# Blocks 0 to 3 of the split activations move from 64 bytes past the weights' base to 0, 16, 32 and 48

## What was changed

Each of the 16 blocks of a set gets a place of its own: 1024 times its number plus a skew of 0, 16, 32, 48 bytes for blocks 0, 1, 2, 3, and of 64 bytes for blocks 4 to 15. The tensors `xhi` and `xlo` begin 64 bytes earlier and are 64 bytes longer, so blocks 4 to 15 and all other buffers stay where they were, and blocks 0 to 3 begin at 0, 16, 32 and 48 bytes past the weights' base in `xhi`, and 256 bytes later in `xlo`. All six sets have the same table. ScalarE and VectorE write two blocks with one instruction as before, now with the blocks 1040 bytes apart in the pairs (0, 1) and (2, 3). The order of the products and their operands' sizes are the same. `gate_row`, `gamma` and `beta`, which share memory with the two tensors, begin 64 bytes earlier.

```diff
+SKEW = [(0, 16, 32, 48, 64)] * 6
+
+def skew(n, kt):
+    return SKEW[n][min(kt, len(SKEW[n]) - 1)] // 4
+
+def block_of(x, n, kt):
+    first = S * kt + skew(n, kt)
+    return x[:, first:first + S]
+
+def blocks_of(x, n, b):
+    first, step = 2 * b * S + skew(n, 2 * b), S + skew(n, 2 * b + 1) - skew(n, 2 * b)
+    return x[:, first:first + 2 * step].rearrange("p (k t) -> p k t", k=2)[:, :, 0:S]
...
         at_shi = place[0]
-        place[0] += SHIFT
         at_xhi = place[0]
-        xhi = sb("xhi", [P, KT, S], F32R)
-        place[0] += APART
-        at_xlo = place[0]
-        xlo = sb("xlo", [P, KT, S], F32R)
+        xhi = sb("xhi", [P, KT * S + SHIFT // 4], F32R)
+        at_xlo = at_xhi + 4 * KT * S + APART
+        place[0] = at_xlo
+        xlo = sb("xlo", [P, KT * S + SHIFT // 4], F32R)
...
-                    act.activation(xhi[:, 2 * b:2 * b + 2].rearrange("p k t -> p (k t)"), ps[:, b], ACT.Copy)\
+                    act.activation(blocks_of(xhi, n, b), ps[:, b].rearrange("p (k t) -> p k t", k=2), ACT.Copy)\
...
-                                ins = pe.matmul(o, w[:, k, P * m:P * m + P], a[:, kt], start=begins and n == 0 and m % 2 == 0,
+                                ins = pe.matmul(o, w[:, k, P * m:P * m + P], a(kt), start=begins and n == 0 and m % 2 == 0,
...
-                                ins = pe.matmul(o, a[:, kt, P * m:P * m + P], w[:, k, :], start=begins and n == 0,
+                                ins = pe.matmul(o, a(kt)[:, P * m:P * m + P], w[:, k, :], start=begins and n == 0,
```

More of the change, by code:

```diff
@@ L502, in x_upper_modulated @@
                         act.wait_ge(odd_modulated, 4 * (n - 4) + b // 2 + 1)
-                    act.activation(xhi[:, 2 * b:2 * b + 2].rearrange("p k t -> p (k t)"), modulated[:, b % 2], ACT.Copy)\
+                    act.activation(blocks_of(xhi, n, b), modulated[:, b % 2].rearrange("p (k t) -> p k t", k=2), ACT.Copy)\
                        .then_inc(xhi_ready, 1)
@@ L883, in x_rest @@
                     dve.wait_ge(xhi_ready, 8 * n + b + 1)
-                    hi = xhi[:, 2 * b:2 * b + 2].rearrange("p k t -> p (k t)")
-                    lo = xlo[:, 2 * b:2 * b + 2].rearrange("p k t -> p (k t)")
-                    dve.tensor_tensor(lo, ps[:, b] if src is None else src[:, b % 2], hi.bitcast(F32), ALU.subtract)\
+                    full = ps[:, b] if src is None else src[:, b % 2]
+                    dve.tensor_tensor(blocks_of(xlo, n, b), full.rearrange("p (k t) -> p k t", k=2),
+                                      blocks_of(xhi, n, b).bitcast(F32), ALU.subtract)\
                        .then_inc(xlo_ready, 1)
@@ L1424, in transpose_rows, with tokens, blocks_in @@
                             ins.then_inc(xT_done, 1)
+            def tokens(n):
+                return (lambda kt: block_of(xhi, n, kt)), (lambda kt: block_of(xlo, n, kt))
+            def blocks_in(hi, lo):
+                return (lambda kt: hi[:, kt]), (lambda kt: lo[:, kt])
             def bank_pair(c, i=None, per=0):
@@ L1452, in product, with chunk @@
                                 o = ps[:, 2 * (c % 2) + m, 0:width]
-                                ins = pe.matmul(o, a[:, kt, P * m:P * m + P], w[:, k, :], start=begins and n == 0,
+                                ins = pe.matmul(o, a(kt)[:, P * m:P * m + P], w[:, k, :], start=begins and n == 0,
                                                 stop=ends and n == 2, skip_group_check=True)
                 ins.then_inc(weights_used, 1)
-            def chunk(g0, c, form, left=(xhi, xlo), tiles=4, k0=0, i=None, per=0, chunks=0, fresh=None, beside=None):
+            def chunk(g0, c, form, left, tiles=4, k0=0, i=None, per=0, chunks=0, fresh=None, beside=None):
                 bank_pair(c, i, chunks)
@@ L1509, in _ @@
             transpose_rows(0, mem_nat, mem_landed, (16, 16))
-            chunk(AT["k_mem"], CH["k_mem"], "T", fresh=0)
-            chunk(AT["v_mem"], CH["v_mem"], "N")
+            chunk(AT["k_mem"], CH["k_mem"], "T", tokens(0), fresh=0)
+            chunk(AT["v_mem"], CH["v_mem"], "N", tokens(0))
             pe.wait_ge(x_landed, 16)
@@ L1517, in _ @@
             for n in range(6):
-                product(g + n // 2, n % 2, c, "N", (xhi, xlo), 3 * n, min(3, KT - 3 * n), LATENT + IDX_DIM + IDX_HEADS, n == 0,
+                product(g + n // 2, n % 2, c, "N", tokens(1), 3 * n, min(3, KT - 3 * n), LATENT + IDX_DIM + IDX_HEADS, n == 0,
                         n == 5, fresh=1)
@@ L1523, in _ @@
                 for half in range(2):
-                    product(g + s, half, c, "T", (xhi, xlo), 4 * s + 2 * half, 2, 512, s == 0 and half == 0, s == 3 and half == 1)
+                    product(g + s, half, c, "T", tokens(1), 4 * s + 2 * half, 2, 512, s == 0 and half == 0, s == 3 and half == 1)
                 if s == 2:
@@ L1535, in _ @@
                     ins.then_inc(small_T, 1)
-            chunk(g + 4, c + 1, "T")
+            chunk(g + 4, c + 1, "T", tokens(1))
             g, c = AT["v_moba"], CH["v_moba"]
@@ L1553, in _ @@
                 for half in range(2):
-                    product(g + s, half, c + s // 4, "N", (xhi, xlo), 4 * (s % 4) + 2 * half, 2, 512, s % 4 == 0 and half == 0,
+                    product(g + s, half, c + s // 4, "N", tokens(1), 4 * (s % 4) + 2 * half, 2, 512, s % 4 == 0 and half == 0,
                             s % 4 == 3 and half == 1)
@@ L1558, in _ @@
                     bank_pair(CH[name] + half)
-                    product(AT[name], half, CH[name] + half, form, (ckhi, cklo), 0, 2, 512, True, True)
+                    product(AT[name], half, CH[name] + half, form, blocks_in(ckhi, cklo), 0, 2, 512, True, True)
             with pe.Fori(0, 3) as i:
                 for q in range(2):
-                    chunk(AT["qk"] + 4 * q, CH["qk"] + q, "T", i=i, per=8, chunks=1)
+                    chunk(AT["qk"] + 4 * q, CH["qk"] + q, "T", tokens(1), i=i, per=8, chunks=1)
             pe.wait_ge(idx_relu, IDX_HEADS)
@@ L1572, in _ @@
                     for n in range(4):
-                        product(g0 + 2 * q + n // 2, n % 2, c, "T", (xhi, xlo), 8 * (q % 2) + 2 * n, 2, 512, q % 2 == 0 and n == 0,
+                        product(g0 + 2 * q + n // 2, n % 2, c, "T", tokens(1), 8 * (q % 2) + 2 * n, 2, 512, q % 2 == 0 and n == 0,
                                 q % 2 == 1 and n == 3, i, 8)
@@ L1603, in _ @@
                     g, c = g0 + 8 * unit, c0 + 3 * unit
-                    chunk(g, c, "T", (ohi, olo), 2, 0, i, 16, 3)
-                    chunk(g + 2, c + 1, "T", i=i, per=16, chunks=3)
-                    chunk(g + 6, c + 2, "T", (ohi, olo), 2, 8, i, 16, 3)
+                    chunk(g, c, "T", blocks_in(ohi, olo), 2, 0, i, 16, 3)
+                    chunk(g + 2, c + 1, "T", tokens(1), i=i, per=16, chunks=3)
+                    chunk(g + 6, c + 2, "T", blocks_in(ohi, olo), 2, 8, i, 16, 3)
             wide("out1", 4, reads_of=(c0 + 10, c0 + 11))
@@ L1609, in _ @@
             transpose_rows(2, res, res_ready, (1, 2, 3))
-            chunk(AT["q_mem"], CH["q_mem"], "T", fresh=2)
+            chunk(AT["q_mem"], CH["q_mem"], "T", tokens(2), fresh=2)
             c = CH["q_mem"]
@@ L1640, in _ @@
                 for q in range(2):
-                    chunk(AT["up1"] + 4 * q, CH["up1"] + q, "T", i=i, per=8, chunks=1, fresh=3 if q == 0 else None)
+                    chunk(AT["up1"] + 4 * q, CH["up1"] + q, "T", tokens(3), i=i, per=8, chunks=1, fresh=3 if q == 0 else None)
             wide("down1", FC, (dhi, dlo[0]), (CH["up1"] + 2 * FC - 2, CH["up1"] + 2 * FC - 1))
@@ L1647, in _ @@
             for half in range(2):
[L1648 to L1652, removed]
+                product(g, half, c, "T", tokens(4), 8 * half, 8, P, half == 0, half == 1, fresh=4)
+            chunk(AT["lstm_q"], CH["lstm_q"], "T", tokens(4))
+            chunk(AT["lstm_k"], CH["lstm_k"], "T", tokens(4))
+            chunk(AT["lstm_v"], CH["lstm_v"], "N", tokens(4))
+            chunk(AT["lstm_v"] + 4, CH["lstm_v"] + 1, "N", tokens(4))
             def gate_columns():
@@ L1712, in _ @@
                 name, form = ("lstm_o", "T") if n < 2 else ("fourier", "N")
-                chunk(AT[name] + 4 * (n % 2), CH[name] + n % 2, form, beside=heads_beside(n))
+                chunk(AT[name] + 4 * (n % 2), CH[name] + n % 2, form, tokens(4), beside=heads_beside(n))
             def f_tokens(h):
@@ L1763, in _ @@
             for q in range(2):
-                chunk(AT["up2"] + 4 * q, CH["up2"] + q, "T", fresh=5 if q == 0 else None)
+                chunk(AT["up2"] + 4 * q, CH["up2"] + q, "T", tokens(5), fresh=5 if q == 0 else None)
             gate_rows(1)
@@ L1767, in _ @@
                 for q in range(2):
-                    chunk(AT["up2"] + 8 + 4 * q, CH["up2"] + 2 + q, "T", i=i, per=8, chunks=1)
+                    chunk(AT["up2"] + 8 + 4 * q, CH["up2"] + 2 + q, "T", tokens(5), i=i, per=8, chunks=1)
             pe.wait_ge(gate_ready, 2)
```

## The computation

```python
proj = x @ w_in                                   # first block: 2048 x 9552
merged = g_a * (o_a @ w_o_dsa) + g_b * (o_b @ w_o_moba)
x = layer_norm(ALPHA * x + merged @ w_out, ...)
q = x @ w_q;  k, v = split(mem @ w_kv)            # cross-attention to the memory
g, u = split(x @ w_ffn_in);  y = (silu(g) * u) @ w_ffn_out
...
p = modulate(rms_norm_2(x, norm1_w), shift1, scale1) @ w_in      # second block
x = x + gate1 * (mix @ w_out)
u = depthwise_conv_centred(modulate(rms_norm_2(x, norm2_w), shift2, scale2) @ w_up, ...)
x = x + gate2 * ((silu(a) * v) @ w_down)
```

## Where the time went without the edit

| | before |
|---|---|
| time, median of 3 runs | 2692.74 us (2692.53 to 2694.37) |
| profiled execution, its own time | 2693.34 us |
| profiled execution, span | 2691.7 us |
| granted TensorE clock, mean | 0.984 |
| TensorE busy (matmul) | 2588.6 us, 96%, 18094 instructions |
| TensorE weight load busy | 2416.8 us, 90% |
| VectorE busy | 1649.6 us, 61% |
| ScalarE busy | 1253.4 us, 47% |
| DMA | 579.04 MB, mean 215 GB/s |

### One profiled run, no edit

One profiled execution on the slowest core, in us unless ns is written; L12 is line 12 of the kernel. 1 busy time (PEld: TensorE's weight loads), 2 busy tenths in 40 slices (PEclk: granted clock), 3 DMA queues, 4 the chain that ended last, 5 costly groups with the idle time before them and its releaser, 6 DMA issues.

```text
span 2691.7 us, 46200 instructions
## 1 busy us (share of the span) xinstructions
PE 2588.6 (96%) x18094; PEld 2416.8 (90%) x18094; DVE 1649.6 (61%) x1911; ACT 1253.4 (47%) x1513; POOL 87.1 (3%) x141
## 2 busy tenths in 40 slices
PE   7999999999889999999999979999899999999997
PEld 7979999999779999999988868978799999997885
DVE  3555466456758777767777764555656565655555
ACT  3454465444454444444444454434445555554443
POOL 0000000000101000000000010000000000000000
PEclk9999999999999999999999989999899999999998
DMA  7445534557646888888877725425355555555552
GB/s 272 175 154 195 184 138 156 188 216 280 253 157 266 313 335 314 336 311 336 338 291 293 277 110 188 156 95 187 125 175 186 186 187 187 187 187 187 187 197 99
DMA packets 79993, 579.04 MB, mean 215 GB/s; under 512 B 8880, under 2 KB 9008, under 8 KB 9776
## 3 DMA queue, kind: packets, MB, share of 16 engines
q1 hardware_dynamic: 64208, 465.60, 47.0%
q0 software_dynamic: 14000, 101.46, 9.8%
q10 hardware_dynamic: 1712, 10.95, 1.1%
HBM read 575.87 MB, written 2.10 MB: 215 GB/s over the span
## 4 chain that ended last, share of the span: by engine, by line
PE 95%; DVE 2%; issue 1%; POOL 1%; ACT 1%; DMA 0%; DVEq 0%; ACTq 0%; POOLq 0%; SPq 0%
PE ps L1449 59%; PE ps L1488 25%; PE ps L1453 7%; POOL small L401 1%; PE ps L1686 0%; DVE res L1118 0%; PE ps L1422 0%; DMA mem_nat<-in_mem 0%; DVE xlo L886 0%; DVE xn L1147 0%; PE ps L1549 0%; PE ps L1720 0%; PE ps L1752 0%; PE ps L1731 0%; PE ps L1582 0%
## 5 line engine op out<-in xcount | busy, mean ns | idle before, releaser
L867 DVE TENSOR_TENSOR wlo<-raw,whi 128x1024 fp32r<-128x1024 f32 x876 | 1059.0, 1224 | 824.1 <-ACT whi L478 819.4
L478 ACT ACTIVATE whi<-raw 128x1024 fp32r<-128x1024 f32 x876 | 917.3, 1060 | 1072.2 <-PE ps L1449 646.9
L1449 PE MATMUL ps<-xhi,whi 128*128 128x256 f32 x4240 | 1191.1, 281 | 17.1 <-DVE wlo L867 8.2
L1449 PE MATMUL ps<-xhi,wlo 128*128 128x256 f32 x4240 | 1188.4, 280 | 0.0
L1449 PE MATMUL ps<-xlo,whi 128*128 128x256 f32 x4240 | 1187.7, 280 | 0.0
L1449 PEld LDWEIGHTS ps<-xhi,whi 128*128 128x128 f32 x4240 | 798.8, 188 | 18.8 <-issue 11.6
L1449 PEld LDWEIGHTS ps<-xlo,whi 128*128 128x128 f32 x4240 | 800.1, 189 | 0.4
L1449 PEld LDWEIGHTS ps<-xhi,wlo 128*128 128x128 f32 x4240 | 798.7, 188 | 0.0
L1488 PE MATMUL ps<-whi,dhi 128*128 128x512 f32 x704 | 217.7, 391 | 4.1 <-DVE conv L1368 4.1
L893 DVE SCALAR_TENSOR_TENSOR ada<-ada,cb 128x2048 f32<-128x2048 f32 x96 | 219.3, 2285 | 0.0
L1488 PE MATMUL ps<-wlo,dhi 128*128 128x512 f32 x704 | 217.7, 390 | 0.0
(11 more groups left out here) (256 smaller groups left out, 1771.7 us busy)
## 6 DMA issues: line engine op xcount, KB each, us to landing
raw<-in_stream SPq DMA_DIRECT2D x438, 1024.0 KB, 4.8
ada<-in_w_ada POOLq DMA_DIRECT2D x96, 1024.0 KB, 6.7
gamma<-in_ln_g ACTq DMA_DIRECT2D x3, 1024.0 KB, 7.0
beta<-in_ln_b ACTq DMA_DIRECT2D x3, 1024.0 KB, 11.0
mem_nat<-in_mem SPq DMA_DIRECT2D x2, 1024.0 KB, 7.6
res<-in_x SPq DMA_DIRECT2D x1, 2048.0 KB, 21.4
res<-in_x ACTq DMA_DIRECT2D x1, 2048.0 KB, 9.8
out<-xn SPq DMA_DIRECT2D x4, 512.0 KB, 2.7
```

The lines of the kernel that those rows point to most:

```text
L478: act.activation(whi[:, h % 4], raw[g % 4][:, 1024 * half:1024 * half + 1024], ACT.Copy)\
L867: dve.tensor_tensor(wlo[:, h % 4], raw[g % 4][:, 1024 * half:1024 * half + 1024], whi[:, h % 4].bitcast(F32), ALU.subtract).then_inc(lo_re ...
L1449: ins = pe.matmul(o, w[:, k, P * m:P * m + P], a[:, kt], start=begins and n == 0 and m % 2 == 0, stop=ends and n == 2, skip_group_check=True)
```

## A guess before measuring

TensorE was taken as the bound, through matmuls reading blocks 0 to 3. A loss of 8.0 us with activations moving, less at most 1 us given back with them stationary, made +7 us: 2700 us, range 2682 to 2718.

## On the chip

New time over old: 0.9845, so faster.

The changed kernel takes 2652.48 us (median of 4 executions, 2650.7 to 2653.68), the kernel before 2693.5 us. The ratio is 0.9845, with a 95% interval of 0.9832 to 0.9858: 41 us, or 1.5%, faster. The forecast was 2700 us.

A forecast was written before the change was run, and what follows sets the result against it.

The forecast's parts named there:

- TensorE bounds the stretch: Where the change acts, TensorE was taken as the bound: the chain that ended last is 95% TensorE.
- the writes in two pieces cost nothing: Two-piece writes of the split activations: a few dozen instructions off the TensorE path; low-half writers show 0% of the chain.
- the moved blocks would be a little slower, the more the lower the offset: Activation-moving products on blocks 0 to 3: 4, 3, 2, 1 ns slower, mean 2.5 ns on 3180 matmuls, 8.0 us.
- only the pace of matmuls that read blocks 0 to 3 counts: On TensorE, only matmuls reading the moved blocks were counted: 3180 with activations moving, 192 with them stationary.
- The 10.8 ns that were left over: Activation-moving products: 117.5 ns per matmul over a 100 us stretch, less 106.7 ns for 256 columns at 2.4 GHz.
- The rival that was named: Blocks 0 to 3: offsets below 64 halve stream collisions, 3180 x 5.4 ns = 17 us saved, 2676 us; faster by over 0.2%: 0.30.

## Review

### Why the prediction of 2700 us was wrong

The main cause of the measured 41 us: the matmuls on the twelve blocks that did not move, and on two other unmoved buffers, went from a long rhythm of 117.8 ns between starts to a short one of 113.3 ns, which gave 36.8 and 3.0 us. The moved blocks themselves became slower on the mean and cost 2.3 us. Both rhythms belong to the same instructions at the same addresses and the same granted clock of 1.00: the kernel before already ran one stage, the cross-attention's query product, at 113.3 ns, and a kernel with only block 0 displaced, by 16 bytes, ran its first SwiGLU layer in the long rhythm and its last gated layer in the short one within one execution.

What the staircase of 0, 16, 32 and 48 bytes does is to set the short rhythm anew in nearly every chunk of products (192 matmuls, 12 on each of the 16 blocks): in 58 of 66 chunks of the changed kernel block 5 goes at 113.3 ns, against one in the kernel before. `gate_row`, `gamma` and `beta`, which moved as well, are not the cause: two kernels that have them at their new places and other offsets of the blocks gained nothing (2693.66 and 2693.87 us).

- The stay at 0 wipes out what came before, as far as the traces show. In the changed kernel block 0 comes to 120 ns between starts whether the chunk comes from the short rhythm, the long one or a pause; then the distances in blocks 1 to 3 are the same in chunk after chunk to a nanosecond or two, and 113.3 ns follows. The two chunks whose block 0 ran at the lower clock, about 213 ns apart, came out in the long rhythm. With block 0 alone at 0 bytes, too, every chunk without a break (a wait, or other matmuls in between) came out alike, but in the long rhythm, and the time stayed at 2693.66 us.
- The way out decides which rhythm it is. With 0, 16 and 32 bytes and then 64, the 48 left out, every chunk without a break came out in the long rhythm: 2693.87 us, no gain.
- A stay at 48 alone does not choose a rhythm. With four blocks at 48 and no staircase, some stages ran long and some short in one execution, and the executions scattered from 2661.89 to 2686.23 us; the four executions of the changed kernel lie within 3.0 us.
- The offsets as such are no gain: with all blocks at 48 the matmuls took 118.3 ns and the kernel 2700.24 us.
- Where other matmuls or waits break in between the blocks, as in the mLSTM's output product, blocks 5 to 9 stay at 117.8 ns in the changed kernel as well.

Point by point:

- That TensorE bounds the stretch, and that the writes in two pieces cost nothing, held: the chain that ended last is 95% TensorE in both profiles, and a write of two blocks took VectorE 681 ns before and after and ScalarE 622 and 626 ns in the four sets that are read from PSUM.
- That the moved blocks would be a little slower, the more the lower the offset, held on the mean alone; the size was put at 2.5 ns a matmul and 8.0 us, and measured 0.7 ns (118.5 against 117.8) and 2.3 us. At 0, 16, 32 and 48 bytes it was 2.0, 1.6, -1.5 and 0.6 ns: the block at 32 bytes got faster.
- The step that failed: "only the pace of matmuls that read blocks 0 to 3 counts". It took the distance between two matmuls as a property of the operands' places, so that unmoved blocks could not change. The runs show a state that lasts from block to block and is set by what ran before. So twelve of sixteen blocks were left out of the sum, and they gave 36.8 us.
- The 10.8 ns that were left over above 106.7 ns (256 columns at 2.4 GHz) were averaged over one stretch of 100 us. Had the distances been read stage by stage, the stage at 113.3 ns would have stood out, and with it 4.5 ns that were free to win on some 12700 matmuls, 57 us at most.
- The rival that was named, collisions halved on the moved blocks with 2676 us, had the direction but the wrong blocks: those got no faster on the mean.

The Trainium skill's page "TensorE: Matmul & The Clock Gate", section "Back-to-back issue gap", gives 262 cycles at the full clock as the gap of a matmul of 256 columns by itself, without a weight load, an estimate of 109.2 ns at 2.4 GHz. It says that in a stream of pairs of weight load and matmul the distance is set by both. The pairs here took longer than that gap, 113.3 ns in the short rhythm and 117.8 ns in the long one; no run shows what the weight load has to do with the two.

What stays open: what in the chip makes the two rhythms (a meeting of the two operand streams is only a guess; no run separates them), whether 16 and 32 are needed between 0 and 48, whether the kernel without the block at 48 missed the gain for want of that offset or of a fourth displaced block, why the kernel before, with no staircase, stays in the long rhythm from one execution to the next (2690.97 to 2696.33 us in 25), and whether another path sets the short rhythm at less than the 5 ns a matmul that the displaced blocks cost over it. That cost is small change: the fastest of the four executions of the kernel with one block at 48 bytes took 2647.4 us, and that one came by luck.

### What to carry to other kernels

Read the distance between starts of equal matmuls stage by stage, not the duration of one and not one average: two values on the same instructions mean that a state outlives the instruction, and that the better one can perhaps be set on purpose. A small change of operands' addresses then has to be judged by what runs after it, on operands that nobody touched. If executions of one program scatter by a per cent, compare the distances in each stage before averaging them, since each stage may have started in another rhythm.

### What the runs showed of the hardware

- Back-to-back pairs of a 128x128 weight load and a 256-column matmul in fp32r went at 113.3 or 117.8 ns with the moving blocks 64 bytes past the weights' alignment, at about 120 ns with a block at 0 and at 118.3 ns with blocks at 48, all at the full clock. At a granted clock of 0.50 they went at 213.3 ns, which is 256 columns at 1.2 GHz with nothing left over.
- Which of 113.3 and 117.8 it is can last over a whole stage: over 22 chunks of 192 matmuls for the long one and 21 for the short one, in one execution of the kernel with one block at 48.
- Executions can scatter by a per cent: 2647.4 to 2672.44 us with one block at 48 and 2669.05 to 2696.72 us with all blocks at 64 and a cut matmul, while those of the kernels with a block at 0 stay within 3.0 to 6.7 us. A block at 0 is not needed for that: the kernel before, all at 64, stayed within 5.4 us and the one with all blocks at 48 within 2.5 us.
- A cut of one matmul into two of 128 columns leaves the rhythm after it as it was in most chunks; in three it went from 118 to 113.3 ns at the cut.
